# Linear attention: ten cache units moved one or two tiles later under loads that keep their place

**Profiler page.** One profiled execution on the slowest core, in us unless ns is written; L12 is line 12 of the kernel. 1 busy time (PEld: TensorE's weight loads), 2 busy tenths in 40 slices (PEclk: granted clock), 3 DMA queues, 4 the chain that ended last, 5 costly groups with the idle time before them and its releaser, 6 DMA issues.

```text
span 2144.3 us, 44495 instructions; the slowest of 8 cores (2122.3 to 2144.3 us)
## 1 busy us (share of the span) xinstructions
PE 1921.0 (90%) x16003; PEld 1056.6 (49%) x16003; DVE 1319.4 (62%) x2294; ACT 921.3 (43%) x1755; POOL 402.7 (19%) x407
## 2 busy tenths in 40 slices
PE   5789999798688989898999999998899999999894
PEld 3556666565334444455565455554444444444442
DVE  3466678578546656465665433349666666567787
ACT  1334233233434534355665322226756565333434
POOL 1000000100345646211110000004300000033332
PEclk9899999999799999999999999999999999999997
DMA  9754742640958888866665565646543221522221
GB/s 163 129 119 105 160 91 53 112 75 4 154 101 173 168 191 167 152 104 122 122 126 108 99 125 99 122 111 206 155 84 70 43 40 31 105 70 70 77 63 62
DMA packets 77865, 231.99 MB, mean 108 GB/s; under 512 B 9042, under 2 KB 38610, under 8 KB 67284
## 3 DMA queue, kind: packets, MB, share of 16 engines
q0 software_dynamic: 41984, 149.80, 41.4%
q1 hardware_dynamic: 35668, 79.35, 11.2%
HBM read 339.21 MB, written 39.70 MB: 177 GB/s over the span
## 4 chain that ended last, share of the span: by engine, by line
PE 59%; DVE 14%; DMA 11%; issue 8%; ACT 5%; POOL 2%; DVEq 1%; ACTq 0%; POOLq 0%; SPq 0%
PE ps L2162 15%; PE ps L1844 10%; PE ps L1200 6%; DMA sb_xr<-kb 6%; PE ps L524 6%; PE ps L531 5%; DVE sb_rtmp L804 3%; PE ps L1290 3%; PE ps L1406 2%; PE ps L2310 2%; PE ps L1194 1%; PE ps L1992 1%; PE ps L542 1%; DVE sb_st L2036 1%; PE ps L1109 1%
## 5 line engine op out<-in xcount | busy, mean ns | idle before, releaser
L2162 PE MATMUL ps<-sb_xT,sb_r 128*128 128x512 bf16 x1280 | 279.5, 379 | 0.0
L524 PE MATMUL ps<-sb_xa,sb_aw 128*128 128x256 bf16 (+1 forms) x1952 | 226.0, 273 | 47.9 <-DMA sb_xa<-xa 20.9
L524 PEld LDWEIGHTS ps<-sb_xa,sb_aw 128*128 128x128 bf16 x1952 | 184.9, 99 | 87.3 <-issue 54.6
L2162 PEld LDWEIGHTS ps<-sb_xT,sb_r 128*128 128x128 bf16 x1280 | 124.4, 98 | 146.3
L804 DVE TENSOR_TENSOR sb_rtmp<-ps,sb_tab 128x1024 f32<-128x1024 f32 (+1 forms) x106 | 124.0, 1170 | 77.2 <-PE ps L524 52.8
L531 PE MATMUL ps<-sb_aw,sb_xa 128*128 128x512 bf16 x552 | 136.0, 391 | 10.2 <-DVE sb_rtmp L804 9.7
L748 ACT ACTIVATE sb_P<-ps 128x1024 bf16<-128x1024 f32 x96 | 92.9, 1019 | 108.1 <-PE ps L542 108.0
L2239 DVE SCALAR_TENSOR_TENSOR sb_cacc<-sb_aext,sb_cw,sb_cacc 128x512 f32<-128x512 f32 x88 | 66.1, 751 | 101.2 <-ACT sb_cacc L2209 101.0
L1200 PE MATMUL ps<-sb_r,sb_xT 128*128 128x512 bf16 x496 | 124.3, 396 | 0.0
L1844 PE MATMUL ps<-sb_xT,sb_wm 128*128 128x512 bf16 x512 | 120.8, 379 | 0.0
L856 DVE TENSOR_TENSOR sb_P<-sb_P,sb_mask 128x1024 bf16<-128x1024 bf16 x96 | 64.5, 690 | 72.1 <-ACT sb_P L748 72.1
(11 more groups left out here) (373 smaller groups left out, 3920.0 us busy)
## 6 DMA issues: line engine op xcount, KB each, us to landing
sb_xT<-xg POOLq DMA_DIRECT2D x16, 1024.0 KB, 11.2
sb_xT<-xk POOLq DMA_DIRECT2D x12, 1024.0 KB, 18.3
sb_kvA<-ka POOLq DMA_DIRECT2D x11, 1024.0 KB, 10.3
sb_kvA<-va POOLq DMA_DIRECT2D x11, 1024.0 KB, 14.8
sb_xa<-xa POOLq DMA_DIRECT2D x10, 1024.0 KB, 13.0
sb_xr<-kb POOLq DMA_DIRECT2D x16, 640.0 KB, 17.4
sb_xr<-vb POOLq DMA_DIRECT2D x16, 640.0 KB, 20.4
sb_r<-wu POOLq DMA_DIRECT2D x20, 512.0 KB, 5.1
```

The lines of the kernel that those rows point to most:

```text
L524: ins = t_.matmul(ps[:, a * 256:a * 256 + n], w[0][:, k, (2 * qd + a) * 128:(2 * qd + a + 1) * 128], src(k), start=k == 0, stop=k == 7)
L2162: ins = t_.matmul(ps[:, 0:n], WU(f)[:, k, col:col + 128], xcols(k, c)[:, 0:n], start=k == 0, stop=k == 7)
```

**Timings so far.**

- time, median of 3 runs: 2144.4 us (2140.77 to 2147.49)
- profiled execution, span of the slowest core (core 5): 2144.3 us
- spans of the eight cores: 2122.3 to 2144.3 us
- TensorE busy: 1921.0 us, 90% of the span
- VectorE, ScalarE, GpSimd busy: 62%, 43%, 19%
- chain that ended last: PE, DVE, DMA, issue: 59%, 14%, 11%, 8%
- loads of `kb` in that chain: 6%
- mean granted TensorE clock, core 5: 0.965
- scores of units 0, 1, 2 (tiles 14, 30, 45), second segment starts at: 670.0, 776.1, 881.9 us
- scores of units 8 and 9 (tiles 59, 61) start at: 1083.4, 1109.7 us: 13.1 us a tile

**Computes.**

```python
for (w, r), q, k, v, off in zip(DIL_GROUPS, qs, ks, vs, offsets):   # (128,1) (512,4) (2048,16)
    n_keys = w // r + 1
    ...
    idx = off + t0 + jnp.arange(block)[:, None] - r * jnp.arange(n_keys)[None, :]
    ...
    s = jnp.einsum('bthd,btnhd->bthn', qb, kg) * scale
    s = jnp.where(valid[None, :, None, :], s, -1e30)
    m = jnp.max(s, -1, keepdims=True)
    pe = jnp.exp(s - m)
    den = jnp.sum(pe, -1)
    outs.append(jnp.einsum('bthn,btnhd->bthd', pe, vg) / den[..., None])
    lses.append(m[..., 0] + jnp.log(den))
wts = jax.nn.softmax(jnp.stack(lses, 0), axis=0)
return jnp.sum(wts[..., None] * jnp.stack(outs, 0), axis=0)
```

```python
S = jnp.exp(b_last)[..., None] * S + jnp.einsum(
    'bhsk,bhsv->bhkv', kb * jnp.exp(b_last[:, :, None, :] - b), vb)
```

**Modification.** One list changes: the tiles at which units 0 to 9 compute. Scores, exp, masks, products and division of a unit move together on all engines. `KV_AT` is not touched, so the loads of units 0 to 2 are still issued at the same tiles of the history; those of units 3 to 10 go with the unit before, as they did. Units 0 and 1 go from the tiles in which GpSimd also issues x blocks to tiles in which it does not; unit 2 goes to tile 46, in which GpSimd now issues two x blocks ahead of the loads of unit 3.

```diff
         STATE_AT = {10 + (b * 36) // 16: b for b in range(16)}
-        UNIT_LIST = [14, 30, 45, 49, 51, 53, 55, 57, 59, 61]
+        UNIT_LIST = [16, 32, 46, 50, 52, 54, 56, 58, 60, 62]
         UNIT_AT = {i: b for b, i in enumerate(UNIT_LIST)}
```

**Outcome.** Run time stayed within half a per cent, down by 0.39%.

| | before | after |
|---|---|---|
| time, median | 2144.6 us | 2134.6 us |
| ratio of the undisturbed runs, 95% interval | | 0.9961 [0.9949, 0.9973] |
| span of the slowest core in the profiled execution | 2144.3 us | 2140.8 us |
| mean of the eight cores' spans there | 2132.3 us | 2123.9 us |

What follows compares the result with a forecast made beforehand. The prediction took TensorE to bound the kernel, waiting longest for the near keys of cache units. Removed waits of 13.4 and 2.9 us make 16.3, less 3 us for x blocks, giving 2131 us, range 2125 to 2141.

Steps and rivals of the forecast that it cites:

- 16.3 us of waits for near keys removed: Waits of TensorE in the scores of cache units: 13.4 us at units 0 to 2 and 2.9 us at unit 4.
- 3 us held back for x blocks: History: x blocks share the load queue and a faster history leaves them less time, so 3 us were taken off.
- The step that counted 13.4 us on core 5: Second score segments of units 0 to 2: coming one or two tiles later removes waits of 4.6, 3.8 and 5.0 us.
- TensorE has projections and moments to do meanwhile: History, units 0 to 2: TensorE has other work while the near keys load; no cost was set for this.
- Unit 4 and the weights: Unit 4 waited behind tile 49's gate weights; with unit 3 in tile 50 it should wait about 1.0 us, saving 2.9.
- The small waits stay: From unit 4 on, the spacing of two tiles stays, and the small waits for near keys with it.
- unit 10 would not wait: Unit 9 comes a tile closer to unit 10: 50.1 us between scores become 37, above the 26 needed; nothing lost.

**Why the prediction was right, and where its steps were not.**

The forecast was 2131 us, from 16.3 us of waits for near keys removed less 3 us held back for x blocks; the time came to 2134.6 us, ratio 0.9961 [0.9949, 0.9973], inside the range and to the forecast side. It was right on what the kernel waits for, and close in the total partly by luck: two larger errors, told below, cancelled.

**The main cause of the gain is that the near keys of units 0 to 2 have landed when TensorE comes for them.** (A unit is the decode attention of one sequence; the second half of its scores reads the near keys. Units 0 to 2 stand in the history, tiles 0 to 46 of the loop.) Before, TensorE waited 3.5, 4.2 and 5.1 us for them (means of eight cores); after, 0.1 us in all. With the units left at their old tiles and their loads issued two tiles earlier instead, the three tile groups around them fell from 108.4 to 93.3 us. With the units at the new tiles, their PSUM banks kept apart and the loads of units 0 and 1 made late, waits of 15.1 and 12.6 us came back and the kernel took 2156.3 us beside 2144.3. The step that counted 13.4 us on core 5 (12.8 in the mean) was right in cause and size.

**A term was missing: the clock.** TensorE was granted 1.2 GHz instead of 2.4 in stretches of 3.4 to 10.2 us that began in the three waits or right behind them. After the change the loss in tiles 14 to 47 was 4.8 us instead of 11.8, so with 12.7 us of waits 7.0 us of clock went, 19.7 together. Not all of the 7.0 belongs to the waits for loads: with the loads issued two tiles earlier and the units left in place, the loss went at units 0 and 2 (2.0 to 0 us, 3.0 to 0.6) but stayed at unit 1 (2.8 to 3.0), behind waits for PSUM banks. The trace of before showed it: a projection of 8 matmuls took 3.41 us right behind each of the three waits and 1.73 elsewhere. The Trainium skill, "TensorE: Matmul & The Clock Gate", section "HAM oscillation — how this bites in real kernels", describes matmuls that start cold behind every wait for a DMA; these traces agree, with a granted clock of 0.90 over each of the three tile groups before, and 0.80 and 0.83 where the waits were made longer. Its section on "psum-queue depth-cycling" says that short idle times between groups of matmuls, as banks are cycled, make the clock fall too; with the loads earlier and the unit at the old tile 30, the clock was 0.89 with no wait for a DMA and 3.3 us of waits for banks, which agrees.

**The step that failed: "TensorE has projections and moments to do meanwhile", with nothing set against it.** It took the move itself to be free. It was not: 7.4 us of other waits came in tiles 14 to 47, nearly all for PSUM banks (a bank holds one result of TensorE until another engine has read it). Two round robins over the same banks serve the history, and a unit's three takes two tiles later shift one against the other, so that five results in tiles 14 to 16 took a bank that had been handed out just before. Tiles 14 to 17 became 1.4 us longer although a wait of 3.5 us was gone from them. With the ring shifted back by hand and all else equal, they took 26.3 us instead of 33.1. For the 2.9 us that came in tiles 45 to 47 the banks are read from the order of takes and from what ended the waits; the same remedy gained only 0.6 us there.

**Unit 4 and the weights: a likely cost, and another that was left out.** The prediction blamed unit 4's wait on the gate weights loaded ahead of its keys at tile 49 and took 2.9 us off. The wait fell only from 1.71 to 1.28 us in the mean, and from 3.9 to 3.7 on core 5. The weights do seem to delay the loads, though no run moved them alone: near keys landed 18.4 to 19.1 us after their issue in three traces with the weights right ahead (means of eight cores), and 15.6 to 17.4 us in three with the weights a tile earlier. But with units 3 and 4 at even tiles no low-rank block lies between them, and TensorE came 16.5 us after the issue instead of 17.6. On core 5 the loads were slow besides. The four loads behind unit 3 after the change, on core 2 (936 to 956 us) and then on core 5 (947 to 972 us), windows in which GpSimd's queue held nothing else (packets of the window; then the near keys: count, size, us from issue to landing):

```profile
DMA packets 578, 3.44 MB, mean 172 GB/s; under 512 B 64, under 2 KB 64, under 8 KB 320
...
sb_xr<-kb POOLq DMA_DIRECT2D x1, 640.0 KB, 15.0
```

```profile
DMA packets 578, 3.44 MB, mean 138 GB/s; under 512 B 64, under 2 KB 64, under 8 KB 320
...
sb_xr<-kb POOLq DMA_DIRECT2D x1, 640.0 KB, 20.2
```

On core 2 the near keys landed after 15.0 us and unit 4 did not wait; on core 5 the same loads took 20.2 us to that point. Why the cores differ was not tested.

**"The small waits stay": nearly.** In tiles 53 to 62 the wait for near keys rose from 0.35 to 1.5 us in the mean. A low-rank block lies between two units and gives their load time; with the units at even tiles only two of the six steps between units 3 and 9 hold one, with odd tiles three do. With units 3 to 9 back at the odd tiles the wait was 0.3 us.

**Unit 10 and the x blocks.** That unit 10 would not wait was right: its scores start 41 us behind those of unit 9 (37 forecast), more than the two tiles (26 us) in which the loads of the others just land. The 3 us held back for x blocks were not needed by them: their waits stayed at 3.7 against 3.6 us. That the queue is shared is real, though; with the nine loads of units 0 to 2 two tiles earlier they rose to 8.9 us.

**Left open.** From tile 63 to the merge stage 0.9 us was lost, as much as the clock's share there (0.8 to 1.7 us); it stayed lost with units 3 to 9 at their old tiles, so it is not their move, and its cause was not found. The 1.9 us by which the rest of tiles 14 to 47 grew, neither waits nor clock, are not explained either; with the banks kept apart 0.7 of them went in tiles 14 to 17. In sum the history gave 10.5 us, the full tiles took back 1.4 and the tail 0.9, against 13.3 forecast. That it came so close was luck: 7.0 us of clock not counted as gain and 7.4 us of bank waits not counted as cost cancelled.

**What to carry to other kernels.**

Where TensorE waits some microseconds for a load, look at the matmuls behind the wait: if they run at half clock, the wait can be worth its length and 2 to 3 us more (12.7 us of waits and 7.0 us of clock went together here), unless other waits beside it bring the half clock too. Before moving a piece of work that takes PSUM banks from a ring, replay the order of takes and look for banks that come round at once; a shifted ring cost 6.8 us in four tiles here, and a few skipped turns gave it back. When core 5 of 8 tells another story than the mean, compare a stage that the change does not touch first: it alone differed by 6.4 us.

**What the runs showed of the hardware.**

- Around waits for loads of 3.5 to 5.1 us in the mean TensorE ran at 1.2 GHz for 3.4 to 10.2 us, which cost 2.0 to 3.0 us on top; waits of 12.6 and 15.1 us cost 2.4 and 1.8 us on top. Here the extra did not grow with the wait.
- Without a wait for a load, 3.3 us of waits for PSUM banks within 31.4 us went with a half-clock stretch too (granted clock 0.89); no run tried them alone.
- The same four loads, 3.41 MB on one queue with nothing else on it, had their third landed after 15.0 us on one core and after 20.2 us on another in one execution.
